# Modulation sums over partitions as two column strips, three modulation tiles in each of 32 rounds

## The edit

Each of the twelve sums now takes two matmuls of 512 columns. Their weights are 32 columns wide, a window of the zero tile in which one column is ones, so that sum g lands in row g of a strip of 32 partitions; the twelve sums gather in bank 2. After the last, VectorE copies the two strips, TensorE turns them into columns with four matmuls against the identity, and VectorE adds the bias in four steps for each layer. The 96 tiles are taken three to a round in the first 32 rounds; the loops of TensorE and VectorE over 24 rounds are written out.

```diff
-    THREES, TWOS = 16, 24
+    THREES = SIDE // 3
...
-        return [3 * j + k for k in range(3)] if j < THREES else [2 * j + THREES + k for k in range(2)] if j < THREES + TWOS else []
+        return [3 * j + k for k in range(3)] if j < THREES else []
...
                 pe.wait_ge(summed.sem, summed.at(C) + g * C)
-                for m in range(C):
-                    last = nc.tensor.matmul(core.bank[2][:, bass.ds(g * C + m, 1)], slots[1][:, m * P:m * P + P], core.col("one", 0),
+                if g == 0:
+                    pe.wait_ge(strips_set.sem, strips_set.at(1))
+                for half in range(2):
+                    last = nc.tensor.matmul(core.bank[2][32 * half:32 * half + 32, :], core.zeros[:, 64 - g:96 - g], slots[1][:, 512 * half:512 * half + 512],
+                                            start=(g == 0), stop=(g == S - 1), skip_group_check=True)
+                last.then_inc(column.sem, 1)
+
+            def turn_rows():
+
+                pe.wait_ge(strips_kept.sem, strips_kept.at(1))
+                places = core.ident[0:64, 0:64].rearrange("p (h g) -> p h g", h=2)[:, :, 0:S]
+                for m in range(4):
+                    last = nc.tensor.matmul(core.bank[3][:, m * 2 * S:(m + 1) * 2 * S].rearrange("p (h g) -> p h g", h=2), acc[0:64, m * P:m * P + P], places,
                                             start=True, stop=True)
-                last.then_inc(column.sem, 1)
+                last.then_inc(turned.sem, 1)
...
-            with pe.Fori(0, TWOS // 4) as g:
-                for r in range(4):
-                    round_(g * 4 + (THREES + r), (g + (3 * THREES // C - 1), None) if r == 0 else (None, None))
-            for j in range(THREES + TWOS, PAIRS - 1):
-                round_(j, (S - 1, None) if j == THREES + TWOS else (None, None))
+            for j in range(THREES, PAIRS - 1):
+                if j == THREES + 4:
+                    turn_rows()
+                round_(j, (S - 1, None) if j == THREES else (None, None))
...
+            dve.wait_ge(used.sem, used.at(1))
+            nc.vector.memset(core.zeros[:, 64:65], 1.0).then_inc(strips_set.sem, 1)
             for j in range(THREES):
                 round_(j, ((3 * j, 3 * j + 1), (3 * j + 2,)))
-            with dve.Fori(0, TWOS // 4) as g:
-                for r in range(4):
-                    t = 3 * THREES + 2 * r
-                    round_(g * 4 + (THREES + r), ((t,), (t + 1,)), g)
-            for j in range(THREES + TWOS, PAIRS - 1):
+            for j in range(THREES, PAIRS - 1):
+                if j == THREES + 2:
+                    dve.wait_ge(column.sem, column.at(S))
+                    nc.vector.tensor_copy(acc[0:64, 0:512], core.bank[2][0:64, :]).then_inc(strips_kept.sem, 1)
+                    nc.vector.memset(core.zeros[:, 64:65], 0.0).then_inc(strips_set.sem, 1)
                 round_(j)
...
-            dve.wait_ge(column.sem, column.at(S))
+            dve.wait_ge(turned.sem, turned.at(1))
             for l in range(DEPTH_2):
-                nc.vector.tensor_tensor(core.mod2[:, 48 * l:48 * l + 48, 0], core.bank[2][:, 48 * l:48 * l + 48], core.vcols(f"ada_b{l}"), ALU.add)\
-                    .then_inc(added.sem, 1)
+                by_strip = lambda t: t.rearrange("p (g h m) -> p m h g", h=2, m=4)
+                sums = core.bank[3][:, 0:8 * S].rearrange("p (m h g) -> p m h g", m=4, h=2)
+                for m in range(4):
+                    last = nc.vector.tensor_tensor(by_strip(core.mod2[:, 48 * l:48 * l + 48, 0])[:, m], sums[:, m, :, 6 * l:6 * l + 6],
+                                                   by_strip(core.vcols(f"ada_b{l}"))[:, m], ALU.add)
+                last.then_inc(added.sem, 1)
```

## What the kernel has to compute

```python
D_MODEL, DEPTH_2 = 1024, 2
for l in range(DEPTH_2):
    mod = jax.nn.silu(c) @ ada_w[l] + ada_b[l]          # c: (1, 1024), ada_w[l]: (1024, 6144)
    sh1, sc1, g1, sh2, sc2, g2 = jnp.split(mod[:, None, :], 6, axis=-1)
...
act = jax.nn.gelu(jnp.einsum('thkd,td->thk', expert_u[idx], t))
return jnp.einsum('thk,thkd->td', (g * act), expert_v[idx])
```

## Baseline

| | before |
|---|---|
| median of 3 runs | 2637.8 us (2636.3 to 2638.15) |
| the profiled execution's own time | 2639.43 us |
| its span | 2637.6 us |
| TensorE matmul busy in the span | 2573.4 us (98%) |
| VectorE busy in the span | 1955.3 us (74%) |
| the sums over partitions (L2010) | 192 matmul records, the first at 763.1 us, the last at 1215.1 us |

### One profiled run, no edit

How to read it: one execution, slowest core, us unless ns; L and a number is a source line. 1 busy time by engine, 2 the same in 40 slices (tenths; PEclk the granted TensorE clock), 3 DMA queues, 4 the chain that set the end, 5 groups by cost and what they waited for, 6 DMA issues and landing times. The chain is left out here.

```text
span 2637.6 us, 42173 instructions
## 1 busy us (share of the span) xinstructions
PE 2573.4 (98%) x14666; PEld 2240.8 (85%) x14666; DVE 1955.3 (74%) x2647; ACT 1407.7 (53%) x1803; POOL 0.2 (0%) x4
## 2 busy tenths in 40 slices
PE   9999999999999999999999999999999999999998
PEld 5798888897898899999788998878888888888887
DVE  6688368896787877776645654549889898889897
ACT  4654242385544444444434433447677777777775
POOL 0000000000000000000000000000000000000000
PEclk8999899999999999999999999999999999999999
DMA  8422335525787878776333554439999999999996
GB/s 337 152 100 100 126 106 150 150 80 174 242 299 283 291 268 282 255 284 203 134 118 108 182 181 149 154 127 367 346 355 352 348 364 350 352 349 350 366 349 223
DMA packets 223730, 626.93 MB, mean 238 GB/s; under 512 B 15344, under 2 KB 23568, under 8 KB 223376
## 3 DMA queue, kind: packets, MB, share of 16 engines
q1 hardware_dynamic: 223632, 625.64, 67.1%
HBM read 619.29 MB, written 6.29 MB: 237 GB/s over the span
## 5 line engine op out<-in xcount | busy, mean ns | idle before, releaser
L3373 DVE TENSOR_TENSOR wide_low<-wide,wide_high 128x2048 fp32r<-128x2048 f32 x288 | 657.3, 2289 | 97.4 <-ACT wide_high L3248 95.8
L3248 ACT ACTIVATE wide_high<-wide 128x2048 fp32r<-128x2048 f32 x288 | 552.3, 1918 | 194.6 <-PE bank L3101 138.4
L229 DVE TENSOR_TENSOR expert_tile_low<-slot,expert_tile_high 128x1024 fp32r<-128x1024 f32 x216 | 263.8, 1223 | 127.2 <-ACT expert_tile_high L221 123.7
L221 ACT ACTIVATE expert_tile_high<-slot 128x1024 fp32r<-128x1024 f32 x216 | 227.3, 1054 | 190.2 <-PE bank L238 72.5
L3097 PE MATMUL bank<-wide_high,xg_high 128*128 128x512 f32 x768 | 302.8, 394 | 2.5 <-DVE xg_low L3325 2.5
L3098 PE MATMUL bank<-wide_high,xg_low 128*128 128x512 f32 x768 | 299.5, 390 | 0.0
L3101 PE MATMUL bank<-wide_low,xg_high 128*128 128x512 f32 x768 | 205.6, 389 | 0.0
L237 PE MATMUL bank<-h_high,expert_tile_high 128*128 128x256 f32 x704 | 173.5, 284 | 0.0
L1995 PE MATMUL bank<-expert_tile_high,act_hi 128*128 128x512 f32 x512 | 161.2, 396 | 11.9 <-DVE act_lo L2136 11.9
L238 PE MATMUL bank<-h_low,expert_tile_high 128*128 128x256 f32 x704 | 172.8, 283 | 0.0
L3097 PEld LDWEIGHTS bank<-wide_high,xg_high 128*128 128x128 f32 x768 | 144.3, 188 | 31.2 <-DVE xg_low L3325 2.7
(11 more groups left out here) (532 smaller groups left out, 5062.2 us busy)
## 6 DMA issues: line engine op xcount, KB each, us to landing
wide<-in_moe_gu SPq DMA_DIRECT2D x192, 1024.0 KB, 5.4
wide<-in_moe_d SPq DMA_DIRECT2D x96, 1024.0 KB, 6.4
slot<-in_peer_u SPq DMA_DIRECT2D x128, 512.0 KB, 4.4
slot<-in_peer_v SPq DMA_DIRECT2D x128, 512.0 KB, 4.5
slot<-in_w_in SPq DMA_DIRECT2D x72, 512.0 KB, 3.5
picked_or_ada<-in_ada_w SPq DMA_DIRECT2D x48, 512.0 KB, 5.0
ada_slot<-in_ada_w SPq DMA_DIRECT2D x48, 512.0 KB, 4.7
slot<-in_ffn_gu SPq DMA_DIRECT2D x48, 512.0 KB, 3.4
```

The costliest lines, as they stand in the source:

```text
L221: core.nc.scalar.activation(self.tile_hi[:, place % 2], core.slot[u][:], ACT.Copy).then_inc(self.hi_ready.sem, 1)
L229: core.nc.vector.tensor_tensor(self.tile_lo[:, place % 2], slot[:], self.tile_hi[:, place % 2].bitcast(F32), ALU.subtract)\
L3248: nc.scalar.activation(w_hi[n % NB][:].rearrange("p c n -> p (c n)"), wide[n % U][:], ACT.Copy).then_inc(hi_ready.sem, 1)
L3373: nc.vector.tensor_tensor(w_lo[n % NB][:].rearrange("p c n -> p (c n)"), wide[n % U][:], w_hi[n % NB][:].rearrange("p c n -> p (c n)").bit ...
```

## Timing with the edit

About level: a run takes 0.22% more time than it did.

The changed kernel takes 2642.88 us (median of 14 runs, 2639.4 to 2647.8) beside 2637.79 us for the kernel before (14 runs, 2635.31 to 2640.8). The ratio is 1.0022, with a 95% interval of 1.0014 to 1.0029: it is slower by about 5 us, where 6 us less had been forecast. The profiled execution's span is 2641.6 us.

What follows compares the result with a forecast made beforehand. TensorE was taken as the bound; about 9 us saved on sums and 1 on loop ends, less about 1 for turning rows and 3 to 4 for tile waits, gave 6 us less: 2632 us, range 2624 to 2640.

Steps and rivals of the forecast that it cites:

- the pauses: TensorE's waits for act_lo in three-tile rounds: about seven, each 0.8 us shorter, 10 us against 6.5, 3 to 4 us lost.
- the strips: In TensorE's sums: two strips make a sum 0.9 to 1.2 us instead of 1.8; twelve sums save about 9 us.
- the loop's ends: Loop ends and register work of the rounds go with the change, giving back about 1 us.
- The bound: TensorE bounds the changed stretch: a round without a sum takes 11.3 us, a sum about 1.8 us.
- The check on the first 16 rounds: Three-tile stretch: 190 us for sixteen rounds and five sums, 195.4 taken; the rest is 6.5 us waiting for act_lo.
- The small terms: Loop ends and register work save about 1 us; turning the rows costs about 1 us.
- The step that failed: Three-tile rounds: about seven waits, each 0.8 us shorter with the faster sum, 10 us against 6.5, 3 to 4 us lost.
- The clock, which the sum put at nothing: The forecast's total of 6 us less holds no term for TensorE's clock.
- The other side: Strips run in sequence, sums stay 1.8 us, starved rounds double: 9 us more, 2646 us; chance of slower 0.15.

## Review

### Why the prediction was wrong

The main cause of the 5 us lost: behind a sum the load that refills its slot can start only when the sum has ended. Three tiles to a round need that slot back sooner than two, so the sixteen rounds that got a third tile brought new pauses of TensorE, which with the slower matmuls behind them made these rounds 10.9 us longer. With the eighth result given a place of its own, so that the load need not wait for the sum, the changed kernel took 2622.5 us, 14 us less than the kernel before instead of 5 more, without one pause in the expert rounds.

The forecast was 6 us less. Of the 11 us between it and the result, the pauses carry about 7.5 (11.0 us lost where 3.5 had been counted), the strips 1.7 and the loop's ends 1.

- **The bound.** It was said that TensorE bounds the stage, that a round without a sum takes 11.3 us and a sum 1.8 us. This held: 11.24 us and 1.79 us. The check on the first 16 rounds (195.4 us, of which 190 for rounds and sums, so about the 6.5 us waited) closed only by chance: the first two rounds are shorter, 8.87 and 11.02 us, and the pauses had cost 9.0.
- **The strips.** They were priced at 0.9 to 1.2 us for a sum, 9 us saved in all. The direction was right, the size a little off: a sum costs 1.18 us, at the upper end, and twelve save 7.3 us. The two strips did run side by side: of a sum's four records two start at 762.30 us and two at 762.76. Around them the weight loads do not run ahead: those of the strips begin after 0.35 us of waiting, and the next full-width one after another 0.84 us, for nothing else that the profile shows. The Trainium skill ("TensorEngine Tiling (Array Packing)", Key Properties) says that a change of tiling mode drains TensorE; those gaps agree with it, but no run took the drain apart from the rest.
- **The small terms.** About 1 us was counted for turning the rows, and it measured 1.18 us. The loop's ends were to give back about 1 us. They gave nothing that can be seen: the loop's rounds already took the same 11.24 and 13.03 us as written-out ones.
- **The step that failed.** It read: the pauses get "each ... shorter by the 0.8 us that the sum gains, so 7 x (2.2 - 0.8) = 10 us against 6.5, or 3 to 4 us lost". The number of pauses was about right (eight, against seven forecast). The long ones did not get shorter. Such a pause runs from the end of the sum: load issued, transfer, VectorE's step on the tile, its low part of the activations (`act_lo`), and then the product 5.39 us after the issue (5.19 us before the change), while TensorE has one product (`dot`) to do. The sum's own length is not in that chain, and a pause of 2.29 us became one of 2.40. Only the shorter pauses became shorter with the strips: 1.09 and 0.94 us against 1.72 and 2.18 us in the same places with the old sums and three tiles in 32 rounds; why these did is not shown. Over all pauses the strips took 2.5 us off (13.2 us waited against 15.7), where 0.8 for each of seven, 5.6 us, had been taken off. So the waits grew by 6.7 us, from 6.5 to 13.2, and not by 3.5.
- **The clock, which the sum put at nothing.** This is the larger part of the miss on the pauses. Beyond the 13.2 us waited they cost 6.8 us more, against 2.5 before the change (9.0 less 6.5). Three of the four long pauses, of 2.31 to 2.43 us, are followed by a stretch of about 3.3 us at the lower clock level (granted 0.51), and their rounds took 15.4 us. Round 14 of the kernel before, with a pause of 2.29 us and no such stretch, took 13.84; one of its rounds did hold such a stretch (15.1 us, after a pause of 2.01 us), so the trace before the change already showed the cost. Filling the four long pauses of the changed kernel with products of zeros kept the clock at 1.00 behind them, brought the three rounds to 13.8 to 13.9 us and the kernel to 2638.1 us, about 4 us down. The Trainium skill ("TensorE: Matmul & The Clock Gate", What's actually happening) says that the throttled state is the default and activity releases it; the filled pauses agree.
- **The sum as it came out.** Gains of 7.3 us, less 1.2 for the turn and 10.9 for the new pauses with the clock, make 4.8 us lost over the expert rounds; the medians say 5.1. The two parts of the change pull in opposite ways: strips with the old spread of tiles took 2630.6 us (ratio 0.9972), the old sums with the new spread 2651.7 us (1.0057).
- **The other side.** The way named for a slower kernel had two halves: the strips run one after the other, so that a sum stays at 1.8 us, and the starved rounds double at their full length. The first did not come true; the second nearly did, with 6.7 us more waited against the 9 named, and the clock on top.

### What to carry to other kernels

When a buffer is refilled only after a consumer has read it, the chain to the next use starts at the consumer's end, so do not count on a faster consumer to shorten the wait: here the long pauses stayed at 2.2 to 2.4 us though the sum had become 0.6 us shorter. Price it by the way from the load's issue to the product that needs it, less the work that can run meanwhile. Before side work is packed more densely, look at how many steps there are between two uses of the same slot: three tiles in a round cost TensorE no pause once the result that TensorE reads had its own place. A pause of the engine that sets the time can cost a second time through its clock, so read the length of the whole round and not the wait alone.

### What the runs showed of the hardware

The pauses after which the clock fell are hardly longer than those after which it did not fall at once: behind 2.31, 2.40 and 2.43 us the first pair of matmuls already took 1.2 us, behind 2.20 us in the changed kernel and 2.29 us before the change it took 0.73 to 0.74. Round 9 of the kernel before, with a pause of 2.01 us, fell to the lower level too, but only some five matmuls later, and its 15.1 us hold about 1.8 us of it. With the old sums and three tiles in 32 rounds a pause of 2.37 us was followed by a clock of 1.00 and a round of 13.9 us, while those of 2.43, 2.44 and 2.47 us fell a few matmuls later (granted 0.50 to 0.52) and took 15.5 us each. Two pauses go against any order by length: the first (kernel before) was followed by the lower clock, the longer second (old sums, three tiles in 32 rounds) was not:

```profile
843.72 0.73 PE L1995 MATMUL bank<-expert_tile_high,act_hi 128*128 128x512 f32 x2 [2.01 <-DVE act_lo L2136]
...
908.13 0.74 PE L1995 MATMUL bank<-expert_tile_high,act_hi 128*128 128x512 f32 x2 [2.37 <-DVE act_lo L2133]
```

So the cost of one pause differs by some 1.7 us from place to place, its length alone does not decide which one pays it, and from these runs that can't be told ahead.
